# Exponential of the decays ahead of the weights' high part on ScalarE

### Which function is being tuned?

```python
u = layer_norm(x) * (1 + scale[:, None, :]) + shift[:, None, :]
proj = u @ w_in
z, xbc, dt_raw, sc_b, sc_c, sc_x, sc_g = jnp.split(proj, [...], axis=-1)
xbc = jax.nn.silu(causal_depthwise_conv(xbc, conv_ssm_w, conv_ssm_b))
...
# scan, per group of 4 heads
a_cum = jnp.cumsum(a_, axis=1)
seg = a_cum[:, :, None] - a_cum[:, None, :]
decay = jnp.exp(jnp.where(causal, seg, -jnp.inf))
cb = jnp.einsum("blgn,bsgn->blsg", c_, b_)
y_diag = jnp.einsum("blsg,blsgr,bsgrp->blgrp", cb, decay, x_)
...
y_a = y @ w_branch_a
y_b = (jax.nn.silu(sc_g) * sc_b * v) @ w_branch_b
mixed = (g_a * y_a + g_b * y_b) @ w_out
return layer_norm(DN_ALPHA * x + gate[:, None, :] * mixed, ln_g, ln_b)
```

### Which lines change?

In the seven places where job `A` follows job `P`, ScalarE's program has the exponential first and then the high part of the unit four places on from `P`. The unit number is the same (`unit[job]` of `A` is one above that of `P`). The other engines' programs, all waits and all data are as before; the last `A`, which follows a `WA`, keeps its place but calls the same function, which by then has nothing left to write below that unit.

```diff
             for job in jobs:
                 kind, i = job
                 t, o = tfill[job], ofill[job]
-                if kind in N_UNITS and kind != "first":
+                decays_follow = kind == "P" and i >= 3 and tile_kind(i)[1] == 0
+                if kind in N_UNITS and kind != "first" and not decays_follow:
                     split_hi(unit[job] + N_UNITS[kind] - 1 + AHEAD)
...
                     wait_t(act, t)
                     a_.activation(e_s[:].rearrange("p h l -> p (h l)"), tb[t % 2][:], ACT.Exp
                                   ).then_inc(t_free[t % 2], 1)
+                    split_hi(unit[job] - 1 + AHEAD)
```

### Where does the old version spend its time?

One profiled execution on the slowest core, in us unless ns is written; L12 is line 12 of the kernel. 1 busy time (PEld: TensorE's weight loads), 2 busy tenths in 40 slices (PEclk: granted clock), 3 DMA queues, 4 the chain that ended last, 5 costly groups with the idle time before them and its releaser, 6 DMA issues.

```text
span 549.1 us, 6967 instructions; the slowest of 8 cores (542.3 to 549.1 us)
## 1 busy us (share of the span) xinstructions
PE 514.5 (94%) x2568; PEld 423.1 (77%) x2568; DVE 261.9 (48%) x403; ACT 231.7 (42%) x308; POOL 298.0 (54%) x427
## 2 busy tenths in 40 slices
PE   2389999999999999999989999999999999998984
PEld 0278688888878888888878888888878888887543
DVE  4788866234414254516523642365335416325625
ACT  0577676443254334633451436134614173253220
POOL 1564545864385759585680479056903685494410
PEclk9999999999999999999999999999999999999999
DMA  8998335745066442943571267134241452339791
GB/s 249 316 334 275 113 78 151 230 147 160 28 187 182 140 155 87 285 152 118 185 230 38 84 189 207 40 115 154 80 151 39 158 159 87 99 111 282 220 317 62
DMA packets 26341, 87.79 MB, mean 160 GB/s; under 512 B 2882, under 2 KB 3138, under 8 KB 26308
## 3 DMA queue, kind: packets, MB, share of 16 engines
q1 hardware_dynamic: 26308, 87.35, 51.4%
HBM read 86.81 MB, written 0.52 MB: 159 GB/s over the span
## 4 chain that ended last, share of the span: by engine, by line
PE 77%; DMA 8%; POOL 5%; DVE 4%; issue 3%; ACT 2%; SPq 1%; DVEq 0%; ACTq 0%; POOLq 0%
PE pair L1073 12%; PE pair L1075 12%; PE pair L1074 12%; PE ows L1220 8%; PE tbs L1275 4%; POOL w_lo L662 4%; PE ows L1073 4%; PE ows L1075 4%; PE ows L1074 4%; PE pair L1134 3%; DMA raw<-w_units 3%; PE tbs L1210 3%; DMA raw_tail<-w_units 3%; DMA xt<-x 3%; PE ows L1098 3%
## 5 line engine op out<-in xcount | busy, mean ns | idle before, releaser
L662 POOL TENSOR_TENSOR w_lo<-raw,w_hi 128x256 fp32r<-128x256 f32 x336 | 245.0, 765 | 176.4 <-ACT w_hi L497 176.2
L1073 PE MATMUL pair<-u,w_hi 128*128 128x512 f32 x352 | 139.7, 397 | 0.0
L1075 PE MATMUL pair<-u,w_lo 128*128 128x512 f32 x352 | 137.4, 390 | 0.0
L1074 PE MATMUL pair<-u,w_hi 128*128 128x512 f32 x352 | 137.2, 390 | 0.0
L497 ACT CAST w_hi<-raw 128x1024 fp32r<-128x1024 f32 x85 | 86.6, 1046 | 49.9 <-DMA raw<-w_units 49.6
L869 DVE SCALAR_TENSOR_TENSOR cv<-pair,par,cv 128x1023 f32<-128x1023 f32 (+2 forms) x72 | 92.0, 1279 | 25.5 <-ACT cv L558 23.8
L1075 PEld LDWEIGHTS pair<-u,w_lo 128*128 128x128 f32 x352 | 66.1, 188 | 13.9
L1073 PEld LDWEIGHTS pair<-u,w_hi 128*128 128x128 f32 x352 | 66.1, 188 | 13.3 <-issue 0.2
L1074 PEld LDWEIGHTS pair<-u,w_hi 128*128 128x128 f32 x352 | 66.2, 188 | 13.3 <-issue 0.2
L896 DVE TENSOR_TENSOR xw<-tbs,wdec 128x512 f32<-128x512 f32 x32 | 20.9, 687 | 95.3 <-PE tbs L1210 95.2
L567 ACT ACTIVATE cv<-cv 128x1024 f32<-128x1024 f32 x24 | 25.4, 1061 | 81.9 <-DVE cv L869 81.9
(11 more groups left out here) (187 smaller groups left out, 626.9 us busy)
## 6 DMA issues: line engine op xcount, KB each, us to landing
raw<-w_units SPq DMA_DIRECT2D x92, 512.0 KB, 4.3
w_win<-w_windows SPq DMA_DIRECT2D x24, 512.0 KB, 6.6
w_sc<-w_mod SPq DMA_DIRECT2D x16, 512.0 KB, 19.8
raw_tail<-w_units SPq DMA_DIRECT2D x12, 512.0 KB, 8.6
xt<-x SPq DMA_DIRECT2D x8, 512.0 KB, 10.2
wm<-w_mod_gate SPq DMA_DIRECT2D x8, 512.0 KB, 5.2
bg_row<-rows SPq DMA_DIRECT2D x3, 256.0 KB, 5.5
x_own<-x SPq DMA_DIRECT2D x1, 512.0 KB, 9.4
```

The source lines that it names most:

```text
L662: last = g_.tensor_tensor(lo_unit(n)[:, j, cs], raw_unit(n)[:, j, cs], hi_unit(n)[:, j, cs], ALU.subtract)
L1073: mm(bank, s_hi, m_hi, start=start, stop=False)
L1074: mm(bank, s_hi, m_lo, start=False, stop=False)
L1075: return mm(bank, s_lo, m_hi, start=False, stop=stop)
```

### How fast was the old version?

| what | value |
|---|---|
| time, median of 3 | 548.76 us |
| the profiled execution's own time | 550.98 us |
| span of the slowest core (core 5) | 549.1 us |
| spans of the other seven cores | 542.3 to 545.1 us |
| TensorE busy | 514.5 us (94%) |
| ScalarE busy | 231.7 us (42%) |
| GpSimd busy | 298.0 us (54%) |
| granted TensorE clock, core 5 | 0.998 |
| TensorE idle before the transposes of L1210, put down to the exponential of L610, core 5 | 2.9 us, 3 times |
| the same on cores 0, 1, 3, 4, 6, 7 | 0.3, 1.0, 0.6, 0.6, 0.3, 0.9 us |
| the same on core 2 | none on TensorE's matmuls |
| ScalarE idle before `w_hi` (L497) until a load of `raw` landed, core 5 | 49.6 us, 16 times |

### What was predicted before the run?

TensorE was taken to bound the kernel, busy for 514.5 of 549.1 us on the slowest core. Core 5 would lose 2.9 us; somewhat less, 2.1, off the median 548.76 gave 546.7 us, range 544.6 to 548.7.

### Did it help?

Change in run time: -0.38%.

The kernel after takes 546.73 us (median of 21 runs), the kernel before 548.76 us (median of 21). The ratio is 0.9962, with a 95% interval of 0.9946 to 0.9978: 2.0 us or 0.4% faster, well inside 2%. In the profiled execution the slowest core's span is 544.5 us instead of 549.1.

A forecast was written before the change was run, and what follows sets the result against it.

The forecast's parts named there:

- TensorE bounds the kernel, and what it waits for here is a bank: Second half of a group's transposes: TensorE needs the bank the exponential reads; core 5 waited three times, 2.9 us in all.
- With the exponential first, it ends inside the wait for the load: Place on core 5: table load and exponential would end at about 278.8 us, 3.4 us before TensorE gets to these transposes.
- The high part still starts when its data is there: Same place: high part still starts at 281.4 us; where loads land early, later by at most sums' wait and exponential.
- By how much GpSimd and the next load then move back: Where a load lands early: GpSimd and the next load into that slot were to move back by 1 to 3 us.
- A later high part costs no stall: TensorE uses that unit last among the next four, after the tile's second half, transposes and a window; no stall expected.
- Core 5 loses its 2.9 us, the others 0.3 to 1.0: Wait for the exponential's bank: core 5 ends near 546.2 us; the next core, at 545.1, has 0.9 us of it.
- Somewhat less than the full amount, 2.1 us off the median: Whole kernel: slowest core and load lateness vary from run to run, so 548.76 less 2.1 is 546.7 us.
- The feared 555 us from late weights: Strongest opposite case: high part, low part and next load come late in seven places; 548.8 + 7 x 1.3 - 2.9 us.
- The 1.3 us a place: Opposite case: the most TensorE would newly wait for weights at each of the seven places.

### Why was the prediction right?

The cause of the gain is a bank of TensorE's results that ScalarE freed late. The decay sums lay in one of the two banks that a tile's transposes use. ScalarE stood up to 5.6 us at the high part of a unit whose load had not landed, then took the exponential of the sums, and only that freed the bank for the second four transposes. On the slowest core TensorE lost 3.6 us to this in three places, on the others 0.3 to 1.6 us. With the change no core has this wait, and the stretch of the kernel from the first to the last transposes of tiles shrinks by 1.1 us in the mean and by 4.1 us on that core. Three measurements tie the gain to the bank. With the exponential moved the other way, behind the tile's first convolution tap, seven waits of about 3 us made the kernel 19.7 us slower. With the high part held back but the exponential left late, the ratio was 1.0 (0.9981 to 1.002) on a chip at a lower clock. With ScalarE's old order but the sums in another bank, the stretch was 418.1 us on four of the six cores at full clock, against 418.0 to 418.3 us in a repeated profile of the change, and the spans of such cores were 0.9 us shorter in the mean than with the kernel before, while the exponential came as late as ever.

Point by point:

- TensorE bounds the kernel, and what it waits for here is a bank: right. With the exponential still later, some 21 us of wait on every core made the kernel 19.7 us slower.
- With the exponential first, it ends inside the wait for the load, 3.4 us before TensorE gets to these transposes: right. After the change, at the same place, it ended at 275.99 us; the load landed at 278.1 and the transposes began at 279.33, 3.3 us later.
- The high part still starts when its data is there: right at four of the seven places on core 5, the one that was looked at among them, where ScalarE still waited 2.13 us for the load. At the other three it now starts right behind the exponential, which the prediction had allowed for where a load lands early. By how much GpSimd and the next load then move back (1 to 3 us were expected) was not measured.
- A later high part costs no stall: right. TensorE's wait for low parts stayed at 0.9 us or less, and with the high part later still, behind the tap, a core at full clock had a stretch of 418.2 us, the same as with the change.
- Core 5 loses its 2.9 us, the others 0.3 to 1.0: the term was undersized. The row of the matmuls was taken, which shows a gap only from the modelled end of the last matmul. The row of the weight loads has 3.6 us on core 5 and up to 1.6 us elsewhere, and with these the stretches before and after agree to 0.5 us on every core.
- Somewhat less than the full amount, 2.1 us off the median, gives 546.7 us: measured 2.0 us and 546.73 us in one comparison, 1.5 us (548.18 to 546.64) on another chip. That the middle was hit so closely is partly luck. The 2.1 us was a judgement below 2.9 and not a sum. The 2.9 us itself came from one core of one profile, which had more of this wait than any other; the mean core gained 1.1 us, and over the runs on the other chip the slowest core gained 1.4 us in the mean.
- The feared 555 us from late weights did not come: before and after, the one wait for a low part is under 1 us. The 1.3 us a place that it was made of stood on no row.

### What carries over to other kernels?

When an engine in fixed order waits for a transfer, look at what stands behind that wait in its program and who needs it: a short operation that frees a buffer of the bounding engine belongs ahead of a wait that is not urgent. The order was worth as much as the bounding engine's wait, read from its own rows, and no more, however much idle time moved on the other engine. On core 5 ScalarE's wait for loads fell from 49.6 to 26.0 us, and its wait for the sums rose from 3.4 to 11.8, for 2 us of time. Another bank for the sums removed the same wait as the order did, and the two did not add: together they gave 0.9962 of the time before, the order alone 0.9976 on the same chip and 0.9962 on another.

### What was not expected of the hardware?

The table load of the exponential can run ahead of the wait. ScalarE on core 5 in the kernel after, at the first of the eight exponentials:

```profile
94.35 1.28 ACT L611 ACT_TABLE_LOAD   x1
97.93 0.60 ACT L611 ACTIVATE e_s<-tbs 128x512 f32<-128x512 f32 x1 [2.29 <-PE tbs L1266]
```

The first table was loaded while the sums were still awaited; at the fourth exponential the load began only once they were there, at 274.10 us, after 1.24 us of waiting. In the program the first group has one wait instruction in front of the exponential and the later ones have two. That this is the reason was not tried. The kernel before has such an early load too, on core 5 ahead of a tile's SiLU:

```profile
85.65 1.28 ACT L567 ACT_TABLE_LOAD   x1
91.18 1.06 ACT L567 ACTIVATE cv<-cv 128x1024 f32<-128x1024 f32 x1 [4.25 <-DVE cv L869]
```

The load takes 1.28 us each time. At the fourth exponential of core 5 before the change, it began 0.01 us after the end of the high part, and the exponential 0.02 us after the load. The Trainium skill, in "ScalarE: Activation LUTs", section "What ACT_TABLE_LOAD costs", gives the same 1283 ns for the load, and beside it about 1380 ns of draining, 2.66 us for a switch. In this trace the load agrees, and no such draining stands between the instructions: from the end of the high part (282.42 us) to the start of the exponential (283.73 us) are 1.31 us.

The kernel before took 548.2 to 548.8 us on two chips and 558.7 us on a third, where the profiles of four variants of the kernel gave mean clocks by core of 0.963 to 0.988 instead of 0.994 to 0.998. There the kernel with the early exponential and the high part later still was 0.8% faster than the kernel before, more than the removed wait explains, and its mean granted clock was 0.980 against 0.975 of the kernel before. Whether a variant itself raises the clock there was not found out, so differences of half a per cent between variants on such a chip are not put down to a removed wait.
